# Expert rows of a mixture-of-experts stage turned by VectorE in 32x32 blocks, with a second pair of banks for the gate and up products

**Profile.** How to read it: one execution, slowest core, us unless ns; L and a number is a source line. 1 busy time by engine, 2 the same in 40 slices (tenths; PEclk the granted TensorE clock), 3 DMA queues, 4 the chain that set the end, 5 groups by cost and what they waited for, 6 DMA issues and landing times.

```text
span 2377.0 us, 26007 instructions
## 1 busy us (share of the span) xinstructions
PE 2293.3 (96%) x9753; PEld 1335.1 (56%) x9753; DVE 1268.5 (53%) x2617; ACT 580.5 (24%) x1341; POOL 654.2 (28%) x533
## 2 busy tenths in 40 slices
PE   8899999999999999999999999999999999969996
PEld 4676657664444444444444566774464464457884
DVE  4544424454477787776764546667541144652217
ACT  2344433331122222212121211112110031111115
POOL 1000000025435445345346000001752105512215
PEclk9999999999999999999999999999999999979998
DMA  7000210032011101011025310111343012287976
GB/s 239 1 1 1 89 36 1 1 108 98 24 29 36 31 23 36 18 36 36 18 89 168 111 36 14 45 36 40 129 170 123 0 71 99 99 294 233 313 241 264
DMA packets 134973, 204.38 MB, mean 86 GB/s; under 512 B 17480, under 2 KB 75720, under 8 KB 134840
## 3 DMA queue, kind: packets, MB, share of 16 engines
q1 hardware_dynamic: 127208, 183.61, 23.1%
q0 software_dynamic: 6768, 18.80, 2.9%
q10 hardware_dynamic: 864, 0.22, 0.0%
HBM read 172.26 MB, written 36.19 MB: 88 GB/s over the span
## 4 chain that ended last, share of the span: by engine, by line
PE 88%; DVE 4%; POOL 3%; DMA 2%; issue 2%; ACT 1%; SPq 0%; POOLq 0%; ACTq 0%; DVEq 0%
PE banks L172 82%; PE banks L175 6%; DMA arena<-x_scratch 1%; POOL arena L1474 1%; POOL arena L1492 0%; DVE arena L931 0%; POOL arena L1469 0%; POOL arena L260 0%; POOL arena L1475 0%; POOL out_dram L3679 0%; POOL arena L1477 0%; DMA x_scratch<-arena,slots 0%; DVE arena L2075 0%; DVE arena L470 0%; DMA out_dram<-arena 0%
## 5 line engine op out<-in xcount | busy, mean ns | idle before, releaser
L172 PE MATMUL banks<-arena 128*128 128x512 f32 (+13 forms) x8203 | 2148.2, 451 | 39.2 <-DVE arena L483 10.5
L172 PEld LDWEIGHTS banks<-arena 128*128 128x128 f32 (+4 forms) x8203 | 1174.4, 182 | 919.3 <-issue 829.4
L175 PE MATMUL banks<-arena 128*128 128x128 f32 (+2 forms) x1456 | 206.2, 277 | 23.4 <-DMA arena<-x_scratch,slots 6.4
L175 PEld LDWEIGHTS banks<-arena 128*128 128x128 f32 (+2 forms) x1456 | 166.4, 140 | 89.2 <-issue 65.7
L260 POOL TENSOR_TENSOR arena<-arena 128x1 f32<-128x1 f32 (+1 forms) x93 | 78.4, 843 | 454.9 <-DVE arena L2741 311.8
L2205 POOL TENSOR_TENSOR arena<-arena 128x512 f32<-128x512 f32 (+3 forms) x160 | 154.4, 967 | 166.0 <-ACT arena L2016 146.4
L1469 POOL TENSOR_TENSOR arena<-arena 128x512 f32<-128x512 f32 x4 | 9.3, 2320 | 574.6 <-PE banks L175 455.1
L2016 ACT ACTIVATE arena<-arena 128x512 f32<-128x512 f32 (+4 forms) x160 | 81.6, 576 | 314.4 <-DVE arena L2107 313.3
L2075 DVE TENSOR_TENSOR arena<-arena 128x512 f32<-128x512 f32 (+3 forms) x160 | 105.1, 714 | 28.4 <-ACT arena L2008 28.3
L2107 DVE TENSOR_TENSOR arena<-arena,banks 128x512 f32<-128x512 f32 (+4 forms) x160 | 89.6, 625 | 1.1 <-PE banks L175 1.1
L2059 DVE SCALAR_TENSOR_TENSOR arena<-banks,arena 128x512 f32<-128x512 f32 (+3 forms) x128 | 61.4, 540 | 36.5 <-PE banks L172 36.5
(11 more groups left out here) (348 smaller groups left out, 1769.2 us busy)
## 6 DMA issues: line engine op xcount, KB each, us to landing
arena<-in_w_gate_up_dram SPq DMA_DIRECT2D x17, 2048.0 KB, 10.9
x_scratch<-arena SPq DMA_DIRECT2D x40, 512.0 KB, 2.9
arena<-in_w_down_dram SPq DMA_DIRECT2D x17, 1024.0 KB, 12.2
arena<-in_o_w_in_dram SPq DMA_DIRECT2D x32, 512.0 KB, 5.4
arena<-x_scratch SPq DMA_DIRECT2D x32, 512.0 KB, 6.1
arena<-in_x_dram SPq DMA_DIRECT2D x16, 512.0 KB, 7.1
arena<-in_w_in_dram SPq DMA_DIRECT2D x16, 512.0 KB, 7.2
arena<-in_w_xkv_dram SPq DMA_DIRECT2D x4, 2048.0 KB, 11.7
```

Of the source, the lines that this page charges most:

```text
L172: return pe.matmul(o, a, b, start=start, stop=stop)
L175: return pe.transpose(o, a, ident)
```

**Old kernel.**

- time, median of 3 runs: 2379.09 us (2378.26 to 2380.63)
- span of the profiled execution: 2377.0 us
- PE busy: 2293.3 us, 96% of the span
- DVE busy: 1268.5 us, 53%
- ACT busy: 580.5 us, 24%
- POOL busy: 654.2 us, 28%
- HBM traffic over the span: 88 GB/s

**Reference program.**

```python
def grouped_moe(x, router_w, router_bias, w_gate, w_up, w_down):
    ...
    _, idx = lax.top_k(jnp.where(in_grp, sel, -jnp.inf), TOP_K)
    gate = jnp.take_along_axis(scores, idx, axis=-1)
    gate = gate / gate.sum(-1, keepdims=True)
    ...
    def expert_block(args):
        xb, ei = args
        hb = jax.nn.silu(xb @ w_gate[ei]) * (xb @ w_up[ei])
        return hb @ w_down[ei]
    ...
    return y.reshape(B, S, D)

        ff = grouped_moe(x, router_w, router_bias, w_gate[l], w_up[l], w_down[l])
        x = layer_norm(DEEPNORM_ALPHA * x + ff, ln_moe_g[l], ln_moe_b[l])
```

**Change tried.** TensorE still turns the first two blocks. The other 19 are turned by VectorE straight from XG into XT, without PSUM: 16 instructions for each block, and each of them turns eight 32x32 squares (32 partitions, 256 values in each). ScalarE has no copy in it any more, and banks 4 and 5 are no longer needed for turned rows. They hold the gate and up products of every second item, and TensorE waits for the hidden rows of item x-1 in place of those of x before the products of x+1. VectorE keeps its order: it turns block x+1 behind the gated product of item x. A gather waits until VectorE has turned the block that its buffer held.

```diff
         def gather(j):
             c = block_column(TURNED[j])
-            G.wait_ge(xg_turned, 2 * (j - 3))
+            if j < 6:
+                G.wait_ge(xg_turned, 2 * (j - 3))
+            else:
+                G.wait_ge(xt_v, j - 3)
...
-                        if n == 0 and x + 1 in TURNS_IN:
-                            pe_moe_turn(TURNED.index(TURNS_IN[x + 1]))
...
+        def up_bank(x):
+            return 4 * (x % 2)
...
                     need = max(TURNED.index(b) + 1 for b in [("m", x)] + ([("s", QUAD[x])] if x in FIRST else []))
-                    P.wait_ge(xt_a, need)
+                    P.wait_ge(xt_a, 2)
                     P.wait_ge(xt_v, need)
-                    P.wait_ge(ht_done, x)
+                    P.wait_ge(ht_done, x - 1)
                     w = rows_of(x)
                     for m_ in range(4):
-                        gb = bank(m_ // 2)[:, NS * (m_ % 2):NS * (m_ % 2) + w]
+                        gb = bank(up_bank(x) + m_ // 2)[:, NS * (m_ % 2):NS * (m_ % 2) + w]
...
-                for b in TURNS.get(x, []):
-                    pe_moe_turn(TURNED.index(b))
                 if x >= 1:
                     pe_moe_down(x - 1)
...
-                for j in turns_in(x):
-                    act_moe_turned(j)
...
+        def dve_moe_turn(j):
+
+            kind, x = TURNED[j]
+            xg = XG[j % 4]
+            V.wait_ge(d_xg[j % 4], 16 * (j // 4 + 1))
+            for a in range(4):
+                y = FIRST[x] + a if kind == "s" else x
+                lo = 128 if kind == "s" else 32 * a
+                V.wait_ge(gu_done, y - 5)
+                if y % 6 > 3:
+                    V.wait_ge(gs_done, 1)
+                for q in range(4):
+                    m = vec.transpose(XT[y % 6][32 * q:32 * q + 32, :, lo:lo + 32],
+                                      xg[32 * a:32 * a + 32, :].rearrange("p (k q c) -> p k q c", q=4, c=32)[:, :, q, :])
+            m.then_inc(xt_v.sem, 1)
...
                 for j in turns_in(x):
-                    dve_moe_turned(j)
+                    dve_moe_turn(j)
```

More of the change, by code:

```diff
@@ L3861, in act_moe @@
                     C.wait_ge(ht_done, x - 1)
-                    act.activation(GEX[x % 2], bank(0)[:, 0:2 * NS], ACT.Tanh, scale=0.5).then_inc(ge_exp.sem, 1)
+                    act.activation(GEX[x % 2], bank(up_bank(x))[:, 0:2 * NS], ACT.Tanh, scale=0.5).then_inc(ge_exp.sem, 1)
                 for u in units_at(x, "gated"):
                     act_unit(u)
-                for j in turns_in(x):
-                    act_moe_turned(j)
                 for u in units_at(x, "turned"):
@@ L3895, in dve_moe @@
                     V.wait_ge(ge_exp, x + 1)
-                    vs(vec.scalar_tensor_tensor(ge, ge, 1.0, bank(0)[:, 0:2 * NS], ADD, MUL))
+                    vs(vec.scalar_tensor_tensor(ge, ge, 1.0, bank(up_bank(x))[:, 0:2 * NS], ADD, MUL))
                     vs.done()
@@ L3902, in dve_moe @@
                         V.wait_ge(dn_done, last_down(x - 6))
-                    vec.scalar_tensor_tensor(HTs[x % 6], ge, 0.5, bank(1)[:, 0:2 * NS], MUL, MUL).then_inc(ht_done.sem, 1)
+                    vec.scalar_tensor_tensor(HTs[x % 6], ge, 0.5, bank(up_bank(x) + 1)[:, 0:2 * NS], MUL, MUL).then_inc(ht_done.sem, 1)
                 for j in turns_in(x):
-                    dve_moe_turned(j)
+                    dve_moe_turn(j)
                 if x == 15:
@@ L3927, in program @@
         fb_w = [d.again() for d in d_w[0:2]]
-        for d_, n_ in ((xg_turned, 42), (xt_a, 21), (xt_v, 21), (ht_done, 17), (dn_done, 21), (ge_exp, 17), (gu_half, 17)):
+        for d_, n_ in ((xg_turned, 4), (xt_a, 2), (xt_v, 21), (ht_done, 17), (dn_done, 21), (ge_exp, 17), (gu_half, 17)):
             d_.block(n_)
@@ L3949, in sp_all @@
             Y.wait_ge(xn_done, n_xn + UNITS)
-            Y.wait_ge(xg_turned, 42)
+            Y.wait_ge(xt_v, 21)
             Y.wait_ge(gu_done, 17)
```

**Effect.** The kernel now needs 3.2% more time.

| | before | after |
|---|---|---|
| time, median | 2379.04 us (4 runs) | 2454.56 us (4 runs, 2453.49 to 2456.19) |
| ratio, 95% interval | | 1.0318 [1.0304, 1.0333] |
| span of the profiled execution | 2377.0 us | 2454.9 us |

The kernel became 3.2% slower, 75.5 us. The prediction had the side right, and 2401 us was far too low: the time lies above its range.

What follows compares the result with a forecast made beforehand. It took TensorE to bound the expert stage; a later first block, waits for VectorE's turns and savings from hidden turns summed to +20.6 us, plus 1 for VectorE's crowded end: 2401 us, between 2388 and 2424.

Steps and rivals of the forecast that it cites:

- the price of a turn: VectorE's 16 turns of a block: 0.34 us from one to the next, 5.4 us a block, estimated from copies.
- the clock: TensorE's expert stage: busy for the whole stretch at full clock; the sum has no term for a lower clock.
- the first wait: Before item 1: its block comes at 2134.0, 4.4 us later than its start at 2129.56 before the change.
- 12 others: Items waiting for VectorE's block: nine pay 1.8 us each (16 us), three that had a second turn 0.95 (3 us).
- the three with down products of a shared block: Three items whose 7 us of down products hide VectorE's turn and save 0.87 us each (-3 us).
- its 20.6 us: Sum of the first item's delay, the items' waits and the savings: +20.6 us, before 1 us for VectorE's end.
- dearer turns: Case of VectorE's 32x32 turns at 0.45 us each: about 2424 us, the upper end of the range.
- The gain side: TensorE loses 19 turns of 0.87 us, 16.5 us in all, a gain if nothing new had to be waited for.
- The full 16.5 us: All saved if VectorE's turns cost under 0.18 us each and hide behind the down products: 2363 us; faster 0.06.
- The crowded end: VectorE's crowded work at the end of the kernel: 1 us added to the sum.

**Why the prediction was right on the side and wrong on the size.**

The prediction said that VectorE would turn a block only behind the hidden product (its last step on an expert's gate and up products), in a gap that TensorE's 3.44 us of down products cannot fill, and that TensorE would therefore wait before nearly every expert. That holds and is the main cause: the kernel took 2454.6 us, and with nothing moved but the turn, ahead of the gated product, it took 2378.1 us, 76.5 less. Two terms failed: the price of a turn, and the clock, which was put at nothing.

- **The price of a turn was mis-sized.** I put the 16 turns of a block at 0.34 us from start to start, 5.4 us, from the slope and the overlap of copies. They take 0.449 us from one to the next and 7.17 in all. One lasts 0.436, near the 0.42 that the copies' slope gives for 256 values; the overlap was what I got wrong: four copies of 0.282 each fit in 0.88 us, but no turn overlaps the turn before it. Repricing the sum (an item is one expert's work, numbered from 0) adds 1.8 us in the first wait and in 12 others, and 0.8 in the three with down products of a shared block, some 26 us, and takes its 20.6 us to about 46.5; the trace has 49.0 (the first wait 8.45, the idle time before items 2 to 16 56.2, less 15.7 for the turns gone from TensorE between them), 2.3 of it because item 0 ran late and slow in that execution, which the change did not cause.

  The Vector Engine (DVE) Microarchitecture Reference of the Trainium skill (The reshape front-end and per-opcode configuration) says that the 32x32 turn sustains one element per cycle per lane, which agrees with a duration close to a copy's. The Trainium skill's VectorE: DVE Perf Modes (The DRAIN you can't avoid) says that the next operation does not start before the pipe is empty, but that one that is not held starts earlier. Its section on this (Two Vector instructions with no wait between them) gives as a model that an instruction is held when an input or its output starts at another group of 32 partitions than the last one's. The trace agrees: by the diff each turn writes another group than the turn before it, and they don't overlap; the first turn reads and writes at the group of the hidden product, and starts 0.08 us before that ends (2206.65, and 2206.24 + 0.49); the copies, all at the same group, overlap, 0.20 us apart at 0.282 each. No run changed the groups, so that they are the reason is not shown.
- **The clock was left out of the sum.** The prediction kept every product at full clock. TensorE was idle 4.40 us before 11 items; the granted clock over the products behind such a wait was 0.75 to 0.85, and they took 10.5 to 11.8 us in place of 8.9 (8.9 in place of 7.2 in the one item of narrower products). Over items 1 to 15 that is 25.0 us by the trace. With four useless products put into 12 of the waits, items 2 to 15 all read 1.00, and the kernel took 2429.3 us, 25.2 less. The Trainium skill's TensorE: Matmul & The Clock Gate (What's actually happening) says that the engine's default is the low level and that activity lifts it; the trace agrees: 1.00 after 0.83 us of idle, lower after 4.40.
- **Both together make the miss of 53.6 us.** About 26 are the price and 25 the clock. The prediction had itself priced dearer turns: at 0.45 us each, nearly what they cost, it gave about 2424 us (its own terms give 2427). The kernel took some 30 us more, so the right price alone would have left it wrong. With only 12 of 16 turns, so that a block cost VectorE the 5.4 us I had assumed, the kernel took 2419.6 us and not 2401: about 15 of these 18.6 us are products that ran slow, most of them after 2.59 us of idle.
- **The gain side was right.** 0.87 us for each turn on TensorE did go: with the waits out of the way TensorE ran 206 us without a gap, and the time came to 2372.8 us, 0.28% under the kernel before [0.18%, 0.38%]. The full 16.5 us did not come, since the first item still waits for a turn on VectorE: 7.7 us of idle, and its products start 7.1 us later than before (1.9 of them for item 0, slow in that execution) and run at a clock of 0.77, which costs about 2 us more, estimated from their passes in that trace. 15.7 for the other 18 turns less 7.1 and 2 is about the 6.6 us that were measured.
- **The banks were rightly given no part.** With all gate and up products in one pair of banks again the kernel took 2456.2 us, like the changed kernel.
- **The crowded end met its 1 us (1.1 measured) by luck.** In the changed kernel the last item's products ran slow too (21.6 us; 19.4 with the waits filled), and with them at full clock the end took 38.9 us in place of 41.05, less than the 39.9 before. The crowding showed once the waits were gone: with the turns ahead, TensorE came 6.5 us earlier to the loads of token rows, and the time was still that of the kernel before; with the one turn of 7.17 us behind the wait for these rows moved before it, the time fell from 2378.1 to 2372.8 us.

**What to carry to other kernels.**

Work moved off a busy engine is only a gain if its new place in the other engine's order is ahead of the wait it feeds: the same 304 turns cost 75.5 us behind the hidden product and saved 6.2 to 6.6 once they were all turned early enough. When a sum has TensorE waiting a few microseconds in each round, add what the clock takes: here the waits before items 2 to 16 were 56.2 us, and slow products another 25. Price a new instruction from start to start, with no overlap unless a row of that very operation shows one.

**What the runs showed of the hardware.**

- VectorE's 32x32 turn of 32 partitions by 256 values in float32 took 425 to 443 ns, and 449 from start to start, with no overlap between turns, while plain copies of 128x128 values out of PSUM ran 0.20 us apart at 0.282 us each.
- After idle of the same length, 2.59 us, products ran in one item at a clock of 1.00 and in the next at 0.84. After 4.40 us all eleven were slow, at 0.75 to 0.85; in the filled kernel, after 0.83 to 1.67 us, none of items 2 to 15 was: all read 1.00.
- Transfers at a busy share of 1.01 (332 GB/s) over 40 us did not hold up TensorE here.
